# State space outputs in four column strips, and heads of a pair alternating

## The diff under test

The 32 chunk columns of a group become the stationary operand and the 128 columns of its table the moving one, so a product's result has the chunks on 32 partitions. Four groups go to the four strips of 32 partitions of one bank, first their four `ca` products, then their four `toep` products. ScalarE copies the bank to `rows3`, and one beat later TensorE transposes it (four 128x128 transposes) into bank 3, from which ScalarE keeps the outputs as before. The store moves one beat later with it, and the waits on banks 3 and 4 are changed accordingly. Apart from that, in the attention the loop over the two heads of a pair becomes the innermost one, in the scores and in the products with the values.

```diff
+    rows3 = put(list(r), "rows3", [P, TG // 4, P])
...
-                    store_y(o)
+                if b - 2 in Y_AT:
+                    store_y(Y_AT.index(b - 2))
...
-            def keep_y(o):
+            def keep_rows(o):
                 act.wait_ge(y_mm, o + 1)
                 if o:
+                    act.wait_ge(y_turned, o)
+                nc.scalar.activation(rows3[:, :, :].rearrange("p n x -> p (n x)"), psum[4][:, :],
+                                     ACT.Copy).then_inc(rows_kept, 1)
+
+            def keep_y(o):
+                act.wait_ge(y_turned, o + 1)
+                if o:
                     act.wait_ge(ys_stored, 16 * CH * o)
-                src = psum[4][:, :].rearrange("p (g c) -> p g c", g=TG)
+                src = psum[3][:, :].rearrange("p (g c) -> p g c", g=TG)
...
             def outputs(o):
                 pe.wait_ge(out3_loaded, 32 * (o + 1))
                 pe.wait_ge(xs_kept, o + 1)
-                for g in range(TG):
-                    out = psum[4][:, NCO * g:NCO * (g + 1)]
-                    nc.tensor.matmul(out, ca3[:, g, :], xs[:, TG * o + g, :], start=True, stop=False)
-                    mm = nc.tensor.matmul(out, toep3[:, g, :], uown[:, TG * o + g, :], start=False, stop=True)
+                for n in range(TG // 4):
+                    for first, t, rows in ((True, ca3, xs), (False, toep3, uown)):
+                        for e in range(4):
+                            g = 4 * n + e
+                            mm = nc.tensor.matmul(psum[4][NCO * e:NCO * (e + 1), P * n:P * (n + 1)],
+                                                  rows[:, TG * o + g, :], t[:, g, :], start=first, stop=not first)
                 mm.then_inc(y_mm, 1)
+
+            def outputs_turned(o):
+
+                pe.wait_ge(rows_kept, o + 1)
+                pe.wait_ge(z_done, min(o + 2, NT3))
+                if o:
+                    pe.wait_ge(y_kept, o)
+                for n in range(TG // 4):
+                    mm = nc.tensor.transpose(psum[3][:, P * n:P * (n + 1)], rows3[:, n, :], ident[:, :])
+                mm.then_inc(y_turned, 1)
...
-                for half in range(2):
-                    rows = slice(NS * half, NS * (half + 1))
-                    if g == 0:
-                        for n in range(2):
+                if g == 0:
+                    for n in range(2):
+                        for half in range(2):
+                            rows = slice(NS * half, NS * (half + 1))
                             mm = nc.tensor.matmul(psum[5 + half][:, 256 * n:256 * (n + 1)], q[rows, 0, hp, P * n:P * (n + 1)],
                                                   k0[rows, hp, n:n + 2, :].rearrange("p b c -> p (b c)"),
                                                   start=True, stop=True)
...
-                    elif g == 1:
-                        for s in range(4):
-                            out = psum[7][rows, NS * s:NS * (s + 1)]
-                            nc.tensor.matmul(out, v1p[:, s, ch], ptr[:, half, NS * s:NS * (s + 1)], start=True, stop=False)
-                            mm = nc.tensor.matmul(out, v1o[:, s, ch], ptr[0:NS, half, 256 + NS * s:256 + NS * (s + 1)],
+                elif g == 1:
+                    for s in range(4):
+                        cols, rest = slice(NS * s, NS * (s + 1)), slice(256 + NS * s, 256 + NS * (s + 1))
+                        for half, rows, ch in HALVES:
+                            nc.tensor.matmul(psum[7][rows, cols], v1p[:, s, ch], ptr[:, half, cols], start=True, stop=False)
+                        for half, rows, ch in HALVES:
+                            mm = nc.tensor.matmul(psum[7][rows, cols], v1o[:, s, ch], ptr[0:NS, half, rest],
                                                   start=False, stop=True)
...
+                if b - 1 in Y_AT:
+                    outputs_turned(Y_AT.index(b - 1))
```

More of the change, by code:

```diff
@@ L375, in build_program @@
     rot3_loaded, out3_loaded = sem("rot3_loaded"), sem("out3_loaded")
-    cv_done, r_mm, z_done, xx_mm, xs_kept, y_mm, y_kept, ys_stored, y_loaded = (sem(a) for a in (
-        "cv_done", "r_mm", "z_done", "xx_mm", "xs_kept", "y_mm", "y_kept", "ys_stored", "y_loaded"))
+    cv_done, r_mm, z_done, xx_mm, xs_kept, y_mm, rows_kept, y_turned, y_kept, ys_stored, y_loaded = (sem(a) for a in (
+        "cv_done", "r_mm", "z_done", "xx_mm", "xs_kept", "y_mm", "rows_kept", "y_turned", "y_kept", "ys_stored",
+        "y_loaded"))
     a_mm, a2_mm, a_biased, a_min, a_exp, b_mm, b_kept, c_mm, c_kept = (sem(a) for a in (
@@ L1177, in keep_stats @@
                 act.wait_ge(st_mm, 1)
-                nc.scalar.activation(stt[:, :, :].rearrange("p w c -> p (w c)"), psum[3][0:24, 0:2 * P], ACT.Copy).then_inc(st_kept, 1)
+                nc.scalar.activation(stt[:, :, :].rearrange("p w c -> p (w c)"), psum[4][0:24, 0:2 * P], ACT.Copy).then_inc(st_kept, 1)
             def keep_spread(g):
                 act.wait_ge(sb_mm, g + 1)
-                if g == 0:
-                    act.wait_ge(y_mm, NT3)
                 for w, to in enumerate((mb, lb)):
@@ L1256, in _ @@
                 if b in Y_AT:
-                    keep_y(Y_AT.index(b))
+                    keep_rows(Y_AT.index(b))
+                if b - 1 in Y_AT:
+                    keep_y(Y_AT.index(b - 1))
                 if b == STAT_AT - 1:
@@ L2136, in turned_back @@
                 pe.wait_ge(cv_done, o + 1)
+                if o > 1:
+                    pe.wait_ge(y_kept, o - 1)
                 nc.tensor.matmul(psum[3][:, :], swap[:, 1, :], sv3[:, :], start=True, stop=True).then_inc(r_mm, 1)
@@ L2142, in turned_on @@
                 if o:
-                    pe.wait_ge(y_kept, o)
+                    pe.wait_ge(rows_kept, o)
                 nc.tensor.matmul(psum[4][:, :], swap[:, 0, :], sv3[:, :], start=True, stop=True).then_inc(xx_mm, 1)
@@ L2168, in scores @@
                                                   start=True, stop=True)
-                    elif g == 1:
-                        for s in range(4):
-                            n, odd = divmod(s, 2)
+                elif g == 1:
+                    for s in range(4):
+                        n, odd = divmod(s, 2)
+                        for half in range(2):
+                            rows = slice(NS * half, NS * (half + 1))
                             mm = nc.tensor.matmul(psum[5 + half][NS * odd:NS * (odd + 1), 192 * n:192 * (n + 1)],
@@ L2221, in attend @@
                     pe.wait_ge(v2_loaded, 16 * (hp + 1))
[L2222 to L2228, removed]
+                HALVES = [(half, slice(NS * half, NS * (half + 1)), slice(P * hp + HD * half, P * hp + HD * (half + 1)))
+                          for half in range(2)]
+                if g == 0:
+                    for n in range(2):
+                        for kt in range(2):
+                            at = P * (2 * n + kt)
+                            for half, rows, ch in HALVES:
                                 mm = nc.tensor.matmul(psum[7][rows, P * n:P * (n + 1)], v0[:, n + kt, ch],
                                                       ptr[:, half, at:at + P], start=(kt == 0), stop=(kt == 1))
-                    elif g == 1:
-                        for s in range(4):
-                            out = psum[7][rows, NS * s:NS * (s + 1)]
-                            nc.tensor.matmul(out, v1p[:, s, ch], ptr[:, half, NS * s:NS * (s + 1)], start=True, stop=False)
-                            mm = nc.tensor.matmul(out, v1o[:, s, ch], ptr[0:NS, half, 256 + NS * s:256 + NS * (s + 1)],
+                elif g == 1:
+                    for s in range(4):
+                        cols, rest = slice(NS * s, NS * (s + 1)), slice(256 + NS * s, 256 + NS * (s + 1))
+                        for half, rows, ch in HALVES:
+                            nc.tensor.matmul(psum[7][rows, cols], v1p[:, s, ch], ptr[:, half, cols], start=True, stop=False)
+                        for half, rows, ch in HALVES:
+                            mm = nc.tensor.matmul(psum[7][rows, cols], v1o[:, s, ch], ptr[0:NS, half, rest],
                                                   start=False, stop=True)
@@ L2246, in turn_stats @@
                 pe.wait_ge(a_exp, 24)
-                pe.wait_ge(y_kept, NT3)
+                pe.wait_ge(rows_kept, NT3)
                 for w in range(2):
-                    mm = nc.tensor.transpose(psum[3][0:24, P * w:P * (w + 1)], stat[:, w, :], ident[:, :])
+                    mm = nc.tensor.transpose(psum[4][0:24, P * w:P * (w + 1)], stat[:, w, :], ident[:, :])
                 mm.then_inc(st_mm, 1)
@@ L2255, in spread_stats @@
                 pe.wait_ge(sel_done, 2)
+                pe.wait_ge(y_kept, NT3)
                 if g:
```

## The program it belongs to

```python
def s5_ssm(u, lam_re, lam_im, log_dt, b_re, b_im, c_re, c_im, d):
    ...
    xr, xi = jax.vmap(scan_one)(bu_re, bu_im)
    y = (jnp.einsum('blgp,ghp->blgh', xr, c_re.astype(f32))
         - jnp.einsum('blgp,ghp->blgh', xi, c_im.astype(f32))
         + d.astype(f32).reshape(SSM_GROUPS, SSM_GROUP) * u32)
    return y.reshape(B, L, D_SSM).astype(u.dtype)

def dilated_window_attention(q, k, v, bias_tab, window, dilation):
    ...
    s = jnp.einsum('brnqhd,brnkhd->brnhqk', qb, kw).astype(jnp.float32) * (hd ** -0.5)
    ...
    p = jnp.exp(s - m)
    l = jnp.sum(p, axis=-1, keepdims=True)
    o = jnp.einsum('brnhqk,brnkhd->brnqhd', (p / l).astype(v.dtype), vw)

y = s5_ssm(u_ssm, ...)
y = jax.nn.gelu(y)
y = y * jax.nn.sigmoid(y @ w_glu[layer] + b_glu[layer])
```

## Baseline

| what | value |
|---|---|
| time, median of 2 runs | 754.32 us (753.89 to 754.75) |
| the profiled execution's own time, and its span on the slowest core | 754.16 us, 752.4 us |
| TensorE busy, share of the span | 681.2 us, 91% |
| VectorE, ScalarE busy | 440.6 us (59%), 391.3 us (52%) |
| share of the chain that ended last: TensorE, VectorE, ScalarE, DMA | 39%, 22%, 13%, 7% |
| of it L2151 and L2152, the output products | 2% and 2% |
| ScalarE L1119 (keeps the outputs) waiting for L2152, 500 to 600 us | 24.5 us in 2 waits |
| granted TensorE clock: 528 to 532.3 us, 569 to 575.5 us, 580 to 600 us | 1.00, 0.50, 1.00 |
| attention products in the chain, L2229 (two heads, 16 records) | 1.55 us and 1.51 us |
| attention products L2234 with L2235, 446.75 to 448.88 us | 2.1 us for one pair of heads |

### Profiler output for the unedited kernel

How to read it: one execution, slowest core, us unless ns; L and a number is a source line. 1 busy time by engine, 2 the same in 40 slices (tenths; PEclk the granted TensorE clock), 3 DMA queues, 4 the chain that set the end, 5 groups by cost and what they waited for, 6 DMA issues and landing times.

```text
span 752.4 us, 12580 instructions; the slowest of 8 cores (734.1 to 752.4 us)
## 1 busy us (share of the span) xinstructions
PE 681.2 (91%) x5080; PEld 651.4 (87%) x5080; DVE 440.6 (59%) x776; ACT 391.3 (52%) x739; POOL 54.1 (7%) x19
## 2 busy tenths in 40 slices
PE   6997998999999958939799999999899997989995
PEld 6967998999999958939688988899899997979995
DVE  3685957786877263373459643355231447887864
ACT  4767356776687644322255545534122678463453
POOL 1000000000000002221124450000000000000000
PEclk8998999999999979969899999898677999999998
DMA  8899856888678999950746638385854535488741
GB/s 233 274 279 271 248 158 149 207 228 234 194 206 219 267 294 221 254 157 2 235 124 193 190 114 223 131 230 133 250 129 150 169 112 181 128 248 283 253 169 56
DMA packets 123029, 146.64 MB, mean 195 GB/s; under 512 B 35351, under 2 KB 107963, under 8 KB 113244
## 3 DMA queue, kind: packets, MB, share of 16 engines
q1 hardware_dynamic: 122972, 145.85, 67.1%
HBM read 115.10 MB, written 30.73 MB: 194 GB/s over the span
## 4 chain that ended last, share of the span: by engine, by line
PE 39%; DVE 22%; ACT 13%; issue 7%; DMA 7%; SPq 4%; DVEq 0%; ACTq 0%
PE bank L1895 9%; PE bank L1896 9%; PE bank L1897 9%; ACT rgh L854 3%; PE bank L2152 2%; PE bank L2151 2%; DVE tmp L1305 2%; PE bank L2117 2%; DMA w_raw<-w_all 2%; DMA gate_d<-gst 2%; ACT sm L961 1%; DVE rgl L1335 1%; DMA toep<-toep_d 1%; SPq L623 1%; DVE v_t L1648 1%
## 5 line engine op out<-in xcount | busy, mean ns | idle before, releaser
L1335 DVE TENSOR_TENSOR rgl<-w_raw,rgh 128x2048 fp32r<-128x2048 f32 (+1 forms) x36 | 80.9, 2247 | 94.4 <-ACT rgh L854 94.3
L1895 PE MATMUL bank<-hoh,rgh 128*128 128x256 f32 x416 | 128.4, 309 | 1.7 <-DVE rgl L1335 1.7
L1896 PE MATMUL bank<-hol,rgh 128*128 128x256 f32 x416 | 122.0, 293 | 0.0
L1897 PE MATMUL bank<-hoh,rgl 128*128 128x256 f32 x416 | 121.8, 293 | 0.0
L1895 PE MATMUL bank<-h1h,w1h 128*128 128x256 f32 x384 | 111.7, 291 | 7.2 <-DVE w1l L1320 5.3
L1896 PE MATMUL bank<-h1l,w1h 128*128 128x256 f32 x384 | 109.6, 286 | 0.0
L1897 PE MATMUL bank<-h1h,w1l 128*128 128x256 f32 x384 | 109.6, 285 | 0.0
L854 ACT ACTIVATE rgh<-w_raw 128x2048 fp32r<-128x2048 f32 (+1 forms) x47 | 88.4, 1880 | 39.4 <-PE bank L1897 29.4
L1895 PEld LDWEIGHTS bank<-hoh,rgh 128*128 128x128 f32 x416 | 84.9, 204 | 5.5 <-issue 2.9
L1896 PEld LDWEIGHTS bank<-hol,rgh 128*128 128x128 f32 x416 | 84.6, 203 | 2.3 <-issue 2.0
L1897 PEld LDWEIGHTS bank<-hoh,rgl 128*128 128x128 f32 x416 | 84.1, 202 | 0.0
(11 more groups left out here) (357 smaller groups left out, 1619.6 us busy)
## 6 DMA issues: line engine op xcount, KB each, us to landing
w_raw<-w_all SPq DMA_DIRECT2D x50, 1024.0 KB, 6.1
xb<-x_all SPq DMA_DIRECT2D x13, 1024.0 KB, 8.1
xt<-x_tok SPq DMA_DIRECT2D x12, 1024.0 KB, 8.7
u_d<-ev SPq DMA_DIRECT2D x16, 384.0 KB, 8.8
v_u<-u_d SPq DMA_DIRECT2D x48, 128.0 KB
q_d<-stage SPq DMA_DIRECT2D x8, 512.0 KB, 4.9
qraw<-q_d SPq DMA_DIRECT2D x7, 512.0 KB, 9.3
ca_d<-ca SPq DMA_DIRECT2D x8, 384.0 KB, 7.2
```

Of the source, the lines that this page charges most:

```text
L1335: nc.vector.tensor_tensor(lo, w_raw[:, i % 2, :, 0:kt, :], hi.bitcast(F32), ALU.subtract).then_inc(w_lo, 1)
L1895: nc.tensor.matmul(out, ah, bh, start=(start and n == 0), stop=False)
L1896: nc.tensor.matmul(out, ah, bl, start=False, stop=False)
L1897: mm = nc.tensor.matmul(out, al, bh, start=False, stop=(stop and n == len(pairs) - 1))
```

## A guess before measuring

TensorE was taken to set the pace where the change acts. Savings of 19.8 - 4.5 - 1 + 3 + 3 = about 20 us gave 733 us, between 722 and 745; over 2% faster with chance 0.80.

## On the chip

The kernel now needs 3.3% less time.

The changed kernel takes 729.94 us (median; most of its executions lie between 727.6 and 733.7 us) against 754.87 us for the kernel before on the same chips. The ratio is 0.9665, with a 95% interval of 0.9636 to 0.9694: 3.35% faster, about 25 us. Executions of either kernel in which the cores of one die ran slower (764 us and the like) are left out of all ratios.

What follows compares the result with a forecast made beforehand.

Steps and rivals of the forecast that it cites:

- The old stages take 33.3 us: Three stages of output products before: 8.8, 13.7 and 10.8 us, 33.3 us together, all in the chain that ended last.
- The strips overlap: Output products after the change: rotating column strips overlap, so 32 products take an estimated 3.3 us.
- Four transposes cost 1.2 us: Added per output stage on TensorE: four transposes add 1.2 us, from 0.60 us read for two.
- The clock: Old output stages: a product costs 0.43 us, with the granted clock at 0.50 from 569 to 575.5 us.
- strongest rival: Output stages: strips do not overlap, clock stays at half; three stages take 48.5 us, time 769 us; slower given 0.03.
- The second stage starts at half clock and costs 4.5 us more: Second output stage: it starts after an idle wait, likely at half clock, costing up to 4.5 us more.
- The wait for the second stage's tables grows by 1 us: Ahead of the second output stage: the table load hangs on the same products, so the wait grows about 1 us.
- About 3 us back after the stages: After the output stages: what follows no longer starts at half clock, giving about 3 us back.
- ScalarE's extra copies are off the path: ScalarE's added copies of the output bank: 0.6 us, claimed to be off the path.
- The heads overlap by pairs for 3 us: Attention products of two heads, 7 us in all: they overlap by pairs for perhaps 3 us.

## Review

### Why the prediction was right, and in which steps it was not

The prediction was 733 us, between 722 and 745 us, with the change faster; measured were 729.94 us. That the time came so close is in part luck. For the three stages and the attention the prediction took off 15.3 and 3 us; on the mean of the cores the three stages alone gave 25.1 us and the stretch with the attention 7.2 us. Against that, it charged 1 us for a longer wait, while the stretches ahead of the first two stages took back 7.2 us. Errors of some 14 us one way stood against some 7 us the other, and in the time 3 us are left of them. Here are the steps.

**The main cause.** The outputs of the state space branch carry the gain: with them alone changed the kernel took 735.46 us against 755.62 us (ratio 0.9714). Their three stages fell from 32.4 to 7.3 us on the mean of the cores, by two mechanisms. First, four products in four column strips share the time of one: a step of 0.218 us holds four, where one took 0.222 us before. The same products issued strip after strip took 5.9 us a stage in place of 1.9 us, and the kernel 736.63 us. Second, the granted clock no longer falls in the stages. It was 0.81, 0.50 and 0.65 in them before, though TensorE was busy all the time. The kernel before with nothing changed but that each output product moves 128 columns in place of 32 kept the clock at 1.00, 0.81 and 1.00 in the same stages, which then took 23.5 us in place of 32.4 us. It ran in 740.59 us against 754.9 us, a ratio of 0.985 (0.978 to 0.992). That is about 11 us (6 to 17 us by the interval) of the 21.6 us that the outputs bring. From the other side, the order strip after strip, which keeps the clock and gives up most of the overlap, lost only 6 us of the gain. So the clock is worth about half of it, and the runs do not fix the share closer. Why the clock fell stays open; the runs show that with the same loads, and 128 columns moved, it stayed full in the first and third stage.

The Trainium skill, in "TensorEngine Tiling (Array Packing)", section "When to Use Tiling", says that where the moving side has 32 columns, operands can be swapped and four column tiles used. The step of 0.218 us for four products agrees with its factor of four.

The Trainium skill, in "TensorE: Matmul & The Clock Gate", section "What's actually happening", says that the clock follows how busy the array has been recently. The traces agree in so far as the second stage before, which started after a wait of 2.8 us on the mean, ran at 0.50. The clock cannot be read off the profile's busy share, though: that share was 100% in stages with the low clock and in stages with the full one.

**The old stages take 33.3 us.** Close: 32.9 us on the core that was read (its first and third stage ended 0.19 us earlier than the chain's rows suggest), 32.4 us on the mean of the cores.

**The strips overlap.** Right, and the overlap was sized too small. The step was 3.3 us for 32 products, taken from six products that load 16 columns, in 0.62 us. Measured were 1.88 us at the full clock. Six products fill four strips once and two of them again, and 0.62 us is the row's duration with the end of its last product in it. The next row starts 0.55 us after it.

**Four transposes cost 1.2 us.** Mis-sized: 0.35 to 0.44 us at the full clock, 0.71 us at half. The row that this was read from (four records, 0.60 us) was taken for two transposes. It is four, since a transpose leaves one record where a float32 product leaves two. The next row starts 0.44 us later.

**The clock.** The prediction charged the old stages at what they took, so the clock's gain was in its sum, but its text put the whole saving down to the overlap. About half was the clock. Its strongest rival rested on the same blind spot: products that do not overlap and a clock that stays at half, for 769 us. Without most of the overlap (the order strip after strip) the clock was full in stages 1 and 3 and the kernel, new order of heads included, was still 2.5% faster than before.

**The second stage starts at half clock and costs 4.5 us more.** Right in kind, mis-sized: 3.5 us against 1.9 us, so 1.6 us more, as the stage is so short.

**The wait for the second stage's tables grows by 1 us.** This step missed. The idle time grew by 2.7 us (2.8 to 5.5 us, 9.3 us on one core), and the stretch from stage 1 to stage 2 by 3.9 us. The load did depend on the same products, as was said, but it was not they that held it: the issuing engine stood at an earlier load that waits for VectorE (the rotation tables), and on four cores at a weight load behind it, which waits for VectorE too. It had stood at the first of them before the change as well: the load went out 10.3 us after the end of the first stage then, and 13.7 us after it now, on the mean of the cores. VectorE's part was done 6 us after the end of the stage before and 8 to 11.5 us after it now, so it kept little of what the stage had saved. Before, TensorE never waited for it there; now it waits for it on all eight cores (0.8 to 2.4 us), and for the tables later (core 0):

```profile
507.01 2.08 PE L2156 MATMUL bank<-sv,swap 128*128 128x512 f32 x2 [2.39 <-DVE sv L1703]
...
524.66 0.66 PE L2165 MATMUL bank<-ca,xs 128*32 128x128 f32 x8 [3.52 <-DMA toep<-toep_d]
```

These are two idle stretches of TensorE in the changed kernel, in brackets with what ended them. With the tables' load moved ahead of both of them, the wait went to 0 and the kernel to 723.98 us, a ratio of 0.9577 to before, 0.9% below the changed kernel. About half of that wait (2.8 of 5.5 us) was in the kernel before already. Whether the move alone would have helped the kernel before was not run.

**About 3 us back after the stages.** Nearly: the stretches after stages 2 and 3 are 1.0 and 1.3 us shorter, transposes included. After stage 1 nothing came back: TensorE fell idle there, and its clock was 0.51 from 506 to 512.9 us on core 0.

**ScalarE's extra copies are off the path.** Missed, though by little. They took 0.57 to 0.60 us each, as said. But on four of the eight cores the first copy stands for 0.48 us in the chain that ended last. It holds ScalarE's next weight tile, that holds VectorE's, and so the load that stood ahead of the second stage's tables.

**The heads overlap by pairs for 3 us.** Right in kind. The stretch with the attention got 7.2 us shorter, and with nothing but the order of the heads changed the kernel took 752.51 us (ratio 0.9947, 4 us faster). The step took the attention products for 7 us in all. They were 11 us, as the 2.1 us it used for a pair of heads (446.75 to 448.88 us) was only the second half of a run that began at 444.69 us. They take 6.2 us now. About 2 of the 7.2 us were the clock again: before, the stretch took 85.0 us on a core whose clock stayed full and 89.4 us on core 6, where it was 0.94 on the mean. Now it takes 80.0 us on all. Of the 7.2 us, 3.3 us went again ahead of stage 1 in the changed kernel, and 1.8 us with the heads alone. There the wait for ScalarE's scores `tsc` grew on most cores (from 0.8 us in two waits up to 3.7 us), and the granted clock of the stretch, 1.00 on all cores before, fell to 0.80 on one core.

### What to carry to other kernels

Where a run of products loads 128 columns to move few, swap the operands and give neighbours in the instruction order different strips of PSUM partitions; the order matters, not only the shape. Read the granted clock of a stretch beside its busy share: a stretch that is 100% busy at a clock of 0.5 to 0.8 may have a second gain in it, and a trial with more columns moved, whatever it computes, shows its size. Here it was about as large as the one from the overlap. After a stage shrinks, look at what each issuing engine stands at: an in-order queue may hold back a load whose buffer has long been free. Set the time of each issue beside the time its buffer came free, in the kernel before as well.

### What the runs showed of the hardware that was not expected

- More work made a stage faster. 32 products that load 128 columns each took 9.1, 13.7 and 9.6 us when moving 32 columns and 7.1, 9.3 and 7.1 us when moving 128, on the mean of eight cores, at 100% busy in both.
- The clock falls without idle time. In the kernel before it fell to half in stages 1 and 3, some 5.2 us and 3.1 us after their starts on core 6, with TensorE never idle. In stage 2, which starts after a wait, it stayed at half for all 13.7 us on all eight cores. With 128 columns moved it came back to full in that stage.
- Float32 products that load 32 columns and move 128 do not overlap within a strip (0.22 us each), while at a change of strip the last two products of the old one and the first two of the new one share two steps. Issued to four strips in turn, four of them take 0.218 us together.
